# Two output projections by seven block products in place of eight, and a gate-weight load signalled on a shared semaphore

**Profile.** The page is one execution under the profiler, slowest core; times in us unless marked ns, Lnnn a source line. Parts: engine busy times, 40 slices in busy tenths (PEclk is TensorE's granted clock), DMA queues, the critical chain, the costliest instruction groups (busy, mean ns, idle before and its releaser), DMA issues.

```text
span 3025.3 us, 41220 instructions
## 1 busy us (share of the span) xinstructions
PE 2841.0 (94%) x15088; PEld 1753.1 (58%) x15089; DVE 1377.2 (46%) x2323; ACT 846.3 (28%) x1661; POOL 303.8 (10%) x291
## 2 busy tenths in 40 slices
PE   8999999999999978888989898879999999999999
PEld 5665656746888422222323232226877888888887
DVE  5768678644455211112112121124674786555551
ACT  4547365501212211111211121113243544211100
POOL 0101011310001000000000000003111553000000
PEclk9999999999999988999989998989999999999999
DMA  5433425355124899979798989997120222122111
GB/s 226 160 112 132 150 95 205 154 199 194 67 89 166 337 410 405 409 316 402 313 404 348 387 328 410 411 411 290 56 115 17 92 81 98 35 89 86 61 65 60
DMA packets 137826, 634.03 MB, mean 210 GB/s; under 512 B 12848, under 2 KB 55728, under 8 KB 77040
## 3 DMA queue, kind: packets, MB, share of 16 engines
q1 hardware_dynamic: 110832, 562.65, 47.3%
q0 software_dynamic: 10112, 35.66, 3.6%
q10 hardware_dynamic: 16768, 34.17, 3.1%
HBM read 593.89 MB, written 36.44 MB: 208 GB/s over the span
## 4 chain that ended last, share of the span: by engine, by line
PE 79%; DMA 10%; DVE 4%; ACT 3%; issue 2%; POOL 1%; SPq 0%; ACTq 0%; DVEq 0%; POOLq 0%
PE ps L340 27%; PE ps L2767 17%; PE ps L2747 9%; PE ps L2317 9%; DMA slot<-in_w_exp 8%; PE ps L279 3%; PE ps L2464 2%; DMA w_modT<-in_w_modT 2%; PE ps L3030 2%; PE ps L2473 2%; PE ps L3002 1%; PE ps L2738 1%; PE ps L2985 1%; PE ps L2256 1%; ACT decay L1818 1%
## 5 line engine op out<-in xcount | busy, mean ns | idle before, releaser
L2767 PE MATMUL ps<-slot,xT_blk 128*32 128x512 f32 (+1 forms) x3328 | 615.7, 638 | 137.7 <-DMA slot<-in_w_exp 137.3
L2767 PEld LDWEIGHTS ps<-slot,xT_blk 128*32 128x32 f32 (+1 forms) x3328 | 159.3, 128 | 497.3 <-issue 307.5
L2747 PE MATMUL ps<-slot,aT 128*32 128x256 f32 (+1 forms) x2528 | 286.5, 454 | 0.0
L3729 DVE MEMSET b_there<- 128x1 f32 x52 | 3.1, 59 | 494.7 <-DMA b_few<-in_b_gu 482.2
L2747 PEld LDWEIGHTS ps<-slot,aT 128*32 128x32 f32 (+1 forms) x2528 | 111.3, 119 | 183.8 <-issue 152.4
L3733 DVE TENSOR_TENSOR gate<-ps,b_row 128x256 f32<-128x256 f32 (+1 forms) x52 | 29.0, 558 | 344.1 <-PE ps L2767 344.1
L340 PE MATMUL ps<-in_t,in_s 128*128 128x264 f32 x528 | 124.8, 387 | 0.5 <-issue 0.5
L2464 PE MATMUL ps<-hT,slot 128*128 128x512 f32 x256 | 120.7, 604 | 2.2 <-ACT zT L1763 2.1
L2317 PE MATMUL ps<-h_sum,w_sum 128*128 128x384 f32 (+1 forms) x384 | 120.2, 460 | 0.0
L1980 ACT ACTIVATE y_row<-ps 128x512 f32<-128x512 f32 (+1 forms) x52 | 25.5, 490 | 333.2 <-PE ps L2747 333.2
L340 PEld LDWEIGHTS ps<-in_t,in_s 128*128 128x128 f32 x528 | 100.5, 190 | 17.8 <-DVE in_s L429 0.9
(11 more groups left out here) (572 smaller groups left out, 4984.9 us busy)
## 6 DMA issues: line engine op xcount, KB each, us to landing
slot<-in_w_exp SPq DMA_DIRECT2D x384, 1024.0 KB, 11.4
in_w<-in_w_ffn SPq DMA_DIRECT2D x22, 1024.0 KB, 4.8
expert_rows<-zero SPq DMA_DIRECT2D x4, 4608.0 KB, 24.3
slot<-in_w_xbc SPq DMA_DIRECT2D x8, 2048.0 KB, 8.2
sum_here<-sum_rows ACTq DMA_DIRECT2D x32, 512.0 KB, 3.7
w_modT<-in_w_modT POOLq DMA_DIRECT2D x32, 512.0 KB, 3.9
rnn_w<-in_w_rnn SPq DMA_DIRECT2D x16, 1024.0 KB, 4.9
out_w<-in_w_ffn_out SPq DMA_DIRECT2D x8, 1408.0 KB, 7.5
```

Source lines behind the costliest of these rows:

```text
L2747: last = pe.matmul(ps[j * rows:(j + 1) * rows, Y_BANK_OF[s], 0:width], aT[s][:, 2 * half + c, tile * rows:(tile + 1) * rows], slot[4 + k / ...
L2767: last = pe.matmul(GATE_PS[s][tile * rows:(tile + 1) * rows, half, :], xT_blk[:, k, first:first + rows], slot[piece // 4][:, at:at + 512], ...
```

**Old kernel.**

| | us |
|---|---|
| time, median of 3 runs | 3030.26 (3023.73 to 3030.74) |
| span of the profiled execution | 3025.3 |
| `ssd_out` matmuls on TensorE | 614.3 to 724.4 |
| `out2` matmuls on TensorE | 2545.3 to 2602.5 |
| experts' matmuls L2767 and L2747, busy | 615.7 and 286.5 |
| TensorE busy over the span | 2841.0 (94%) |
| VectorE, ScalarE, GpSimd busy | 1377.2, 846.3, 303.8 |

**Task.**

```python
def first_block(...):                      # SEQ = 512 tokens, D = 1024
    ...
    z = p[..., OFF_Z:OFF_F]
    y_ssd = rmsnorm(y * jax.nn.silu(z), ssd_norm_w[layer]) @ w_ssd_out[layer]     # 512x2048 @ 2048x1024
    u = p[..., OFF_F:OFF_GF]...
    u = jnp.fft.fft2(u, axes=(1, 3), norm='ortho').real...
    y_four = u @ w_four_out[layer]
    gate_f = jax.nn.sigmoid(p[..., OFF_GF:OFF_GS])
    gate_s = jax.nn.sigmoid(p[..., OFF_GS:IN_COLS])
    mix = (gate_f * y_four + gate_s * y_ssd) @ w_o[layer]
    x = x + g1 * mix
    ...                                    # 32 experts, top 4
def second_block(...):                     # T = 528 tokens
    ...
    rnn = (rg_lru(forward) + rg_lru(backward)) * jax.nn.gelu(gr)
    mix = g_attn * attn + g_rnn * rnn
    h = h + mix @ w_out[l]                 # 528x1024 @ 1024x1024
    hn = rmsnorm_2(h, norm2_g[l])
    gu = hn @ w_ffn_in[l]
    g, u = gu[..., :D_FF_2], gu[..., D_FF_2:]
    h = h + (jax.nn.silu(g) * u) @ w_ffn_out[l]
```

**Patch.** It computes `ssd_out` and `out2` by `Fast`. For `ssd_out` the norm's factor 1/root no longer scales the input: ScalarE multiplies each of 16 tiles by the norm's weight during `f_in`, and VectorE multiplies each finished pair of output tiles by the root (`rooted`). GpSimd makes the weight sums, VectorE the activation sums. The 32 late rows come by SyncE's queue, and VectorE's 32 sums are spread between the evacuations of `ssd_out`. For `out2` the order of products, banks and evacuations is written out by hand, the row norm takes tiles in another order, and two products of `ffn_in` move ahead of the norm's sum. The recurrent gate weights' load `w_rg` and the recurrent blocks' loads signal on semaphores that the experts' loads used before. Weight slots of the chunks around `ssd_out` trade places.

```diff
-    ssd_out = Dense("ssd_out", io["w_ssd"], [2, 3, 4, 5], 1, 2, 2 * KD, ONE, lambda k, p: gate_yT[:, y_at(k), :], m_k(2 * KD))
+    Y_SLOTS = [2, 3, 4, 2]
...
+    ssd_out = Fast("ssd_out", PAIRS, KD, HT, y_weight, lambda c, l, k: gate_yT[:, c * KD + k, l * HT:(l + 1) * HT],
+                   [y_t[0][:], y_t[1][:], y_quarter(0, 1), y_t[2][:]],
+                   [y_s[0], y_s[1], lambda i: y_weight(i, 1, 0), lambda i: y_weight(i, 0, 1)], [5, 6], [2, 3], [7],
...
-    rnn_loaded = exp_loaded[14:18]
+    rnn_loaded = exp_loaded[4:6] + exp_loaded[14:16]
...
-    s_rg = sem("s_rg")
+    rg_loaded, rg_first = exp_loaded[3], loads2[3]
...
@@ SyncE @@
+        f_in.pe.all(sp)
+        f_in.sums.all(sp)
+        for r in range(LATE):
+            if r >= RING:
+                late_dve.after(sp, f"sum{r - RING}")
+            sp.dma_start(w_modT[r % RING][:], row(io["w_modT"], r)).then_inc(s_modT[r % RING], 16)
+            if r == LATE // 2:
+                ssd_out.pe.after(sp, "p3_0")
+                load_ssd_out(3)
+        late_dve.all(sp)
+        load_chunk(1, io["w_gf"], 0)
+        ssd_out.pe.after(sp, "p3_2")
+        load_chunk(4, io["w_gs"], 0)
+        ssd_out.pe.all(sp)
+        load_chunk(0, io["w_gf"], 1)
...
@@ ScalarE @@
+        def weigh_y(a, b):
+            for j in range(a, b):
+                norm_y.weighed(act, j)
...
         for i in range(PAIRS):
             first(f_in, "first12", "p6", i, f_quarter(i, 0, 1))
...
+            else:
+                weigh_y(8 * i - 16, 8 * i - 12)
             first(f_in, "first22", "p7", i, f_quarter(i, 1, 1))
...
+                weigh_y(8 * i - 12, 8 * i - 8)
             first(f_in, "done21", "p4", i, f_quarter(i, 1, 0))
...
@@ TensorE @@
-        ssd_out.multiply(pe, ready=norm_y.ready_on(pe))
+        norm_y.act.after(pe, f"weighed{2 * KD - 1}")
+        ssd_dve.all(pe)
+        ssd_out.p1(pe, 0, ssd_out_ready[0])
+        norm_y.act.after(pe, "root")
+        ssd_out.p2(pe, 0)
+        f_in.dve.after(pe, f"done12_{PAIRS - 2}")
+        ssd_out.dve.after(pe, "t1")
+        ssd_out.p5(pe, 0)
+        for i in range(PAIRS):
...
-        for j in range(4, KD):
-            out2.ev.after(pe, f"tile{j - 4}")
-            out2.pe.done(out2_part(j, range(KD)), f"tile{j}")
...
+        out2.p1(pe, 0, out2_ready(0))
+        rnn.act.after(pe, f"i1_{LAST}")
+        out2.p1(pe, 1, out2_ready(1))
+        out2.p1(pe, 2, out2_ready(2))
+        out2.dve.after(pe, "t1")
+        out2.p5(pe, 0)
+        rnn.act.after(pe, f"done21_{RNN_PAIRS - 1}")
+        rnn.dve.after(pe, f"done12_{RNN_PAIRS - 1}")
+        out2.p5(pe, 1)
+        out2.p5(pe, 2)
+        out2.p2(pe, 0, ahead)
+        out2.p2(pe, 1, ahead)
+        out2.dve.after(pe, "t2_ahead")
+        out2.p6(pe, 0, ahead)
+        out2.p6(pe, 1, ahead)
+        rnn.dve.after(pe, f"out_{LAST}")
...
         ffn_in.p1(pe, 0, in_ready(0))
-        out2.ev.all(pe)
-        row2_act.after(pe, f"weighed{KD - 1}")
+        ffn_in.p1(pe, 1, in_ready(1))
+        ffn_in.p5(pe, 0)
+        row2_act.after(pe, f"weighed{ROW_ORDER[-1]}")
         ffn_in.p2(pe, 0)
...
-        ffn_in.p1(pe, 1, in_ready(1))
-        ffn_in.p5(pe, 0)
...
@@ VectorE @@
-        for r in range(LATE):
-            dve.wait_ge(s_modT[r % RING], 16 * (r // RING + 1))
...
+        add(ssd_out, "done11", "first11", "p2", ssd_out.c, 0, y_part_of(0, 0, 0))
+        c_row_silu.all(dve)
+        late_sums(0, 5)
+        for i in range(PAIRS):
+            add(ssd_out, "done22", "first22", "p7", ssd_out.b, i, y_part_of(i, 1, 1))
+            if i + 1 < PAIRS:
+                late_sums(9 * i + 5, 9 * i + 8)
+                add(ssd_out, "done11", "first11", "p2", ssd_out.c, i + 1, y_part_of(i + 1, 0, 0))
+                late_sums(9 * i + 8, 9 * i + 11)
+            else:
+                gate_sums(gate_f, gate_f_ready)
+            add(ssd_out, "done12", "first12", "p3", ssd_out.b, i, y_part_of(i, 0, 1))
+            ssd_out.act.after(dve, f"done21_{i}")
+            ssd_out.dve.after(dve, f"done12_{i}")
+            y = y_ssdT[:, 2 * i:2 * i + 2, :]
+            ssd_out.dve.done(dve.tensor_tensor(y, y, root_y[:].unsqueeze(1).broadcast_to([P, 2, SEQ]), ALU.mult), f"rooted_{i}")
+            if i + 1 < PAIRS:
+                late_sums(9 * i + 11, 9 * i + 14)
+            if i == PAIRS - 2:
...
+                dft_dve.done(dve.tensor_tensor(odd_f[:, :, 1:HT], fT[:, :, 1:HT], mirrored, ALU.subtract), "odd")
+                dft_dve.after(dve, "odd")
+                dft_dve.done(dve.tensor_tensor(fT[:, :, 1:HT], fT[:, :, 1:HT], mirrored, ALU.add), "even")
...
@@ GpSimd @@
-        for r in range(LATE):
-            if r >= RING:
-                late_dve.after(pool, f"sum{r - RING}")
-            pool.dma_start(w_modT[r % RING][:], row(io["w_modT"], r)).then_inc(s_modT[r % RING], 16)
+        for i in range(PAIRS):
+            ssd_out.sum_12(pool, i, [ssd_out_ready[i]])
+            ssd_out.sum_3(pool, i)
+            ssd_out.pe.after(pool, f"p2_{i}")
+            ssd_out.sum_4(pool, i)
```

More of the change, by code:

```diff
@@ L335, in bank_2, with product @@
             return self.bank(self.a, i + 1) if self.c is None else self.bank(self.c, i)
-        def product(self, pe, out, lhs, rhs, start):
-            for k in range(self.kh):
+        def product(self, pe, out, lhs, rhs, start, ks=None):
+            for k in ks or range(self.kh):
                 right = rhs(k)
@@ L357, in p2 @@
                     self.last.after(pe, f"done21_{i - 1}")
[L358 to L361, removed]
+            elif i >= len(self.c):
+                self.dve.after(pe, f"done11_{i - len(self.c)}")
+            last = self.product(pe, self.bank_2(i), self.weight(i, 0, 1), lambda k: self.x(1, 0, k), True, ks)
+            if not ks or self.kh - 1 in ks:
+                self.pe.done(last, f"p2_{i}")
         def p5(self, pe, i):
@@ L366, in p5, with p6 @@
                 self.sums.after(pe, "t1")
-            elif i >= 2:
-                self.dve.after(pe, f"done12_{i - 2}")
-            last = self.product(pe, self.bank(self.b, i), self.s_sum[0], lambda k: self.t_sum[0][:, k, :], True)
+            elif i >= len(self.b):
+                self.dve.after(pe, f"done12_{i - len(self.b)}")
+            last = self.product(pe, self.bank(self.b, i), self.sum_at(0, i), lambda k: self.t_sum[0][:, k, :], True)
             self.pe.done(last, f"p5_{i}")
-        def p6(self, pe, i):
+        def p6(self, pe, i, ks=None):
             self.sums.after(pe, f"s2_{i}")
@@ L376, in p6 @@
                 self.sums.after(pe, "t2")
-            last = self.product(pe, self.bank(self.a, i), self.s_sum[1], lambda k: self.t_sum[1][:, k, :], False)
-            self.pe.done(last, f"p6_{i}")
+            last = self.product(pe, self.bank(self.a, i), self.sum_at(1, i), lambda k: self.t_sum[1][:, k, :], False, ks)
+            if not ks or self.kh - 1 in ks:
+                self.pe.done(last, f"p6_{i}")
         def p7(self, pe, i):
@@ L397, in p3 @@
             self.dve.after(pe, f"done22_{i}")
-            last = self.product(pe, self.bank(self.b, i), self.s_sum[3], lambda k: self.x(1, 1, k), False)
+            last = self.product(pe, self.bank(self.b, i), self.sum_at(3, i), lambda k: self.x(1, 1, k), False)
             self.pe.done(last, f"p3_{i}")
@@ L553, in rooted, with weighed @@
             self.act.done(act.activation(self.root[:], ps[:, self.bank, :], ACT.Sqrt, scale=self.scale_by, bias=eps_col), "root")
[L555 to L558, removed]
+        def weighed(self, act, i):
+            self.act.after(act, f"square{i}")
+            self.act.done(act.activation(self.dst(i), self.src(i), ACT.Copy, scale=self.weight(i, 0)), f"weighed{i}")
         def invert(self, dve):
@@ L1074, in program @@
     b_there = area("b_there", [P, 1])
-    exp_loaded = w_loaded + [sem(f"exp_loaded{i}") for i in range(6, 18)]
-    exp_first = loads + [0] * 12
+    exp_loaded = w_loaded + [sem(f"exp_loaded{i}") for i in range(6, 16)]
+    exp_first = loads + [0] * 10
     TURN_AT, DOWN_AT = [8, 4], [10, 6]
@@ L1407, in program @@
+    o2_x.insert(0, at("o2_x0", [P, KD2, H2], AFTER_V - 6336))
+    root_m = at("root_m", [P, T2], FREE + 6 * SLOT_BYTES - T2 * 4)
+    out_w.append(at("out_w2", [P, KF, P], out_w_in_2))
     out_w.append(at("out_w3", [P, KF, P], STAGE + KD * T2 * 4))
-    out2 = Dense("out2", io["w_out2"], [0, 1], 1, 4, KD, H_PARTS, lambda k, p: attnT[:, k, p * H2:(p + 1) * H2], k_m(KD, 4), **second)
-    row2_act = Steps(sem("row2_act"), [n for j in range(KD) for n in (f"weighed{j}", f"square{j}")] + ["root0", "root1"])
@@ L1412, in program, with out2_ready @@
+    out2_first = loads2[0:2]
+    def out2_ready(i):
+        return exp_loaded[i // 2], out2_first[i // 2] + 16
+    ROW_ORDER = [1, 3, 0, 2, 5, 4, 7, 6]
+    row2_act = Steps(sem("row2_act"), [n for q, j in enumerate(ROW_ORDER) for n in (f"weighed{j}", f"square{q}")] + ["root0", "root1"])
```

(157 more changed lines are left out.)

270 lines of the change are left out of this document (152 added, 118 removed), and 5 rows, old and new, of the table out2.

**Predicted.** TensorE was taken to set the pace in both places changed. The terms -13.7 - 7.1 + 6 + 1.5 + 2.5 sum to -10.8 us, from 3030.26 us to a predicted 3019 us, range 3009 to 3031.

**Effect.** New time over old: 1.0054, so slower.

The changed kernel takes 3044.23 us (3043.27 to 3045.85, 4 runs) against 3026.99 us (3022.81 to 3030.74) before: ratio 1.0054, 95% interval 1.0042 to 1.0066. It is slower by about 0.5%. With a fourth execution the median of the kernel before is 3.3 us under the 3030.26 us that the forecast started from. The two profiled executions have spans of 3044.0 and 3025.3 us, 18.7 us apart.

The account below looks back on a forecast made before the run.

Parts of the forecast that it names:

- the second block: Second block: 28/32 of 57.20 us, 7.1 us less, against 2.5 us charged for first waits and a less covered root and reciprocal.
- the columns: Both output projections: a column costs the same in either width, 0.215 us per 256-column piece, 0.43 us per 512-column piece.
- the saving: One block product in eight removed: 13.7 us less in the state-space projection, 7.1 us less in the second block.
- the charge for the late sums: State-space projection: 6 us, as VectorE's 32 late sums and two mirror sums end at 97 us, delaying the last product's evacuation.
- the point where TensorE would not notice: State-space stage: latest end of VectorE's late and mirror sums without delaying TensorE; their forecast end, 97 us, lies 6 us after.
- ScalarE's weighing: Projection before the state-space one: ScalarE's new weighing copies delay evacuations, charged 1.5 us.
- The rival: State-space stage: late sums at 2.9 us hold the last products past the old stage's end; first saving gone, about 3031 us.

**Why the prediction was wrong.**

**The outcome and its main cause.** The forecast was a gain of about 11 us; the change cost about 17 us (3044.23 against 3026.99 us, ratio 1.0054, interval 1.0042 to 1.0066). The main cause is VectorE's queue in the state-space projection. Its 32 late modulation sums ended 113.9 us into a stage whose matmuls need about 97 us, and TensorE's last product waited 12.8 us for an evacuation that stood behind them. The stage grew from 110.7 to 125.3 us. With four buffers for the late rows in place of two, and nothing else changed, the stage took 102.0 us and the kernel 3020.8 us, faster than before (ratio 0.9968, 0.9956 to 0.9981). Of the 29.5 us between the forecast (-10.8) and the difference of the two traces (+18.7), 22.3 lie in this stage (-7.7 forecast, +14.6 measured) and 5.1 in the second block (-4.6 forecast, +0.5 measured).

**Right: the columns, and nearly the saving.** The prediction took 0.215 us for a 256-column piece and 0.43 us for one of 512, so 13.7 us less in the first stage and 7.1 us in the second. With GpSimd's weight sums left out and four buffers, so that VectorE held nothing up, the first stage took 98.2 us, 12.5 us less than before. The second projection took 51.9 us for 57.0, 5.1 us less.

**Wrong: the size of the charge for the late sums.** The prediction charged 6 us for a chain on VectorE: 32 late sums from 12 us into the stage at 2.5 us each, then the two mirror sums, over at 97 us, and behind them the evacuation that the last product waits for. The chain and the wait were named rightly; the 6 us are the term that failed. The late sums started at 17.8 us, ran at 96/32 = 3.0 us each and ended at 113.9 us, and the evacuation began at 118.6 us, 21.6 us later than forecast. The last product began 0.6 us after that and took 6.2 us, which is the stage's 125.3 us. Without any wait the stage would have been 13.7 us shorter than before, so it lost 28.3 us in place of 6.

The larger part is what GpSimd's new weight sums do to VectorE, which the prediction left out. Late sums beside them took up to 3.36 us for 1.23, the activation sums 4.1 to 4.4 us for 2.3. With the weight sums left out, VectorE was busy for 65.2 us of the stage in place of 90.0, the late sums started at 11.6 us, ran at 2.76 us each and ended at 100.1 us, and the stage was 13.7 us shorter. The rest is the rate at which two buffers are reloaded: even so the late sums ended 8 us after the 92 us forecast for them. The Trainium skill, page "SBUF — State Buffer", section "SBUF: two separate sides", states that a VectorE instruction with two inputs in SBUF and a GpSimd instruction that reads SBUF contend for a shared port pair: whichever starts first holds it for the whole instruction and the other "fully blocks". The trace agrees: VectorE's second activation sum began at 617.63 beside a GpSimd add that ended at 619.60, and ended at 621.74, 2.1 us after it, about its undisturbed 2.29 us; the evacuations, with one input in PSUM, stayed at 0.41 us.

**What the profile before would have told.** The prediction began from TensorE setting the pace in this stage. But the late sums filled the old stage as well. They ran from 631.35, the first line below, to 723.4 us, 2.9 us each, with two buffers and no weight sums on GpSimd; the prediction took its rate from a stretch with waits of 1.3 to 1.5 us and left out those of 4.2 and 6.7 us. An estimate from these rows alone: 12 + 32 x 2.9 + 5 is about 109 us. The forecast put the point where TensorE would not notice at 91 us, so the charge would be 18 us in place of 6, and the sum about 1 us lost in place of 11 gained. And the gates' first product that needs a weight sum (the third line, TensorE) began as soon as that sum was done (the second, VectorE), which itself stood behind the late sums and the mirror sums:

```profile
631.35 1.23 DVE L3375 SCALAR_TENSOR_TENSOR w_modT<-w_modT,c_row 128x1024 f32<-128x1024 f32 x1 [8.44 <-ACT c_row L1881]
```

```profile
728.14 0.69 DVE L429 TENSOR_TENSOR s_two<-slot 128x512 f32<-128x512 f32 x1
```

```profile
728.88 3.72 PE L340 MATMUL ps<-hT,s_two 128*128 128x256 f32 x16
```

So VectorE's chain was about as long as TensorE's. In that order of VectorE's queue a shorter TensorE stage had little to gain unless the chain became shorter too; this is read from the rows, no run tried it. The change put work on VectorE and moved a needed evacuation behind the chain. With only the mirror sums moved behind that evacuation, TensorE's gap was 4.5 us shorter and the stage 2.9 us.

**Wrong: the clock was left out.** After gaps of 5.1 and 12.8 us in the first stage and 3.8 us in the feed-forward the next 16 pieces took 6.3 us for 3.6 to 3.7; the mean granted clock in one of those stretches was 0.57 of full speed, so most of it ran at the lower of the two levels, 1.2 GHz for 2.4. That is 2.7 us for each of the two products in the first stage and 2.6 us in the feed-forward. Only the last two of the three lengthened the kernel, by 5.3 us: the first stands ahead of the 12.8 us gap, whose end VectorE's chain set, and without it that gap would have been 2.7 us longer. The same holds for the shorter gaps ahead of it. This too is read from the rows: in the whole chain VectorE never waited for TensorE. The 2.3 us gap with four buffers left the product behind it at 3.69 us.

**Wrong in size: the second block.** 2.5 us were charged for first waits and for a root with less work to cover it. The projection lost 2.0 us of its 7.1, and the feed-forward 5.7 us, so the block as a whole gained nothing. Two products of the feed-forward had moved ahead of the norm's sum, and only one was left to cover the root and 3.46 us of reciprocal behind it. With the two put back behind the sum, the stretch took 15.0 us for 20.8 and the kernel 3039.35 us, ratio 1.0032 (1.0022 to 1.0043) against 1.0054.

**Too much: ScalarE's weighing.** 1.5 us were charged for its 16 copies in the Fourier input projection; that stretch took 51.0 us for 51.3.

**The rival was nearer.** The strongest way to the other side was late sums at 2.9 us each that hold the last products past the old stage's end, at 3031 us. It named the mechanism and nearly the rate (3.0 us measured). It missed the later start, the clock and the feed-forward.

**What stays open.** How to split the stage's loss between reload waits and stretched sums: four buffers gave back 23.3 us, the weight sums' absence 13.7 us, both 27.1 us, so the two overlap and there is no one split. The first 563 us and the stretch with the experts differ by 2.1 and 1.7 us between the two traces. No run isolates them. In the other runs that left this part alone, the state-space stage began anywhere from 612.0 to 616.6 us, so they may be no effect of the change at all. The late rows' reload also moved from GpSimd's queue to SyncE's; no run undoes that alone, but VectorE's waits for the reload were 52.7 us before the change and 31.2 us after it. The recurrent gate weights' load on a shared semaphore has no run of its own either; TensorE never waited for it in either trace.

**What to carry to other kernels.**

Before shortening TensorE's stage, read the in-order queue of the engine that evacuates: if its chain is as long as the matmuls, the saving stops there, and an evacuation placed behind side work turns that into a stall. A ring of two buffers whose reload takes 3.7 us paces 1.3 us of work; two more buffers gave back 23 us here, with nothing else changed. Take the rate of such a chain from its whole length and not from its regular middle. When elementwise work moves to GpSimd beside a busy VectorE, cost it on VectorE too, and keep products behind a reduction to cover the root and reciprocal that follow it.

**What the runs showed of the hardware.**

Two things were not expected. VectorE's sum of 1024 columns with both inputs in SBUF took up to 3.36 us beside GpSimd's adds and 1.23 us without them. VectorE's 2048-column sums took 4.1 to 4.4 us for 2.29 beside them, and GpSimd's own adds 4.3 to 4.4 us for 2.35, so a pair of the two took about 4.4 us at once and would take 4.6 us one after the other: running at once gained next to nothing.

And idle gaps of 3.8 to 12.8 us in the state-space projection and the feed-forward were followed by 16 pieces that took another 1.5 to 3.1 us (5.21 to 6.74 us for 3.6 to 3.7 over all runs), with no order by the length of the gap: one and the same gap of 3.82 us was followed by 5.21 us in one kernel and 6.64 us in another. Gaps of up to 2.3 us in the state-space projection cost only themselves. A gap of 1.91 us in the last projection did too in six traces, but in the two with the feed-forward's products put back the 44 pieces behind it took 11.71 us for 10.03. Why there is open.
